# A hybrid decoder step on one core: the prologue's load order, tile order and slot order are rearranged

### What does this kernel compute?

```python
xn = rmsnorm(x, norm_in)                       # x * rsqrt(mean(x*x) + eps) * norm_in
h = einsum('btd,dc->btc', xn, w_in)            # columns: q, f, i, z (8 heads of 128 each), then the attention branch
q = silu(q_a); sig = sigmoid(f_a)
f = lb + (1 - lb) * sig; k = (1 - lb) * (1 - sig); logf = log(f)   # lb from softmax of lb_logits
o, S_new = hgrn2(q, k, v=i_a, logf, S)         # chunked gated recurrence, one per head
ha = rmsnorm(o, a_gnorm) * silu(z_a)
hb = sliding_window_attention(...) * silu(z_b)
merged = sigmoid(g_a) * (ha @ w_pa) + sigmoid(g_b) * (hb @ w_pb)
y = rmsnorm(x + merged @ w_out, norm_final)
```

### Which lines change?

The norm row is loaded directly after token tile 0. The loads of the q weights go ahead of token tile 3, and the z weights, now in buffers of their own (`wz_raw`, `wz_h`, `wz_l`, in memory that is used later for `ha`), go ahead of tile 6. The rounded and the remaining halves of the first three tiles are made in the order a0 a1 a2 b0 b1 b2 rather than tile by tile. The squares of tiles 0, 1 and 2 come ahead of the rounding of the f weights, and the small operations for `lb` move behind the scaling of tile 2. The rounding of the q weights moves from VectorE to GpSimd, and that of the z weights too. TensorE takes the slots by group of tokens, f0 q0 z0 f1 q1 z1 f2 q2 z2, instead of f0 q0 f1 q1 f2 q2 z0 z1 z2; the first f slot has no transposes within it. The i weights of head 0 are rounded when slot q2 is done.

```diff
--- before.py
+++ after.py
@@ -85,8 +85,8 @@
-        return (self.i * self.per + (self.first + k), (self.first + k) % 2,
-                self.i * (self.per // 2) + (self.first + k) // 2)
+        n = self.first + k
+        return (self.i * self.per + n, n % 2, self.i * (self.per // 2) + n // 2 - (1 if n > 2 and n % 2 == 0 else 0))
@@ -100,9 +100,10 @@
-    arrival = [("in", 0), ("in", 1), ("in", 2), ("turned", 0), ("turned", 1), ("turned", 2), ("in", 3)]
-    arrival += [x for t in range(4, NC + 1) for x in (("in", t), ("turned", t - 1))] + [("turned", NC)]
-    per_tile = lambda first, second: [f"{s}{t}" for kind, t in arrival for s in (first if kind == "in" else second)]
+    arrival = [("in", 0), ("in", 1), ("in", 2)] + [(half, t) for half in "ab" for t in range(3)] + [("in", t) for t in (3, 4, 5)]
+    arrival += [x for t in range(3, NC - 2) for x in (("a", t), ("b", t), ("in", t + 3))] + [(half, t) for t in range(NC - 2, NC + 1) for half in "ab"]
+    per_tile = lambda names, turned, first=0, last=None: [s for kind, t in arrival[first:last]
+                                                          for s in ([f"{x}{t}" for x in names] if kind == "in" else [f"{turned}_{kind}{t}"])]
...
@@ -207,6 +208,11 @@
+        wz_raw = sb("wz_raw", [P, KT, P], where=mg_area)
+        wz_h = sb("wz_h", [P, KT, P], F32R, where=mg_area)
+        wz_l = sb("wz_l", [P, KT, P], F32R, where=mg_area)
+        mg_area.close()
+
...
@@ -384,8 +391,9 @@
-        first_bank = {("f", 0): pj[0], ("q", 0): pj[1], ("f", 1): pj[2], ("q", 1): ps_e, ("f", 2): ps_a, ("q", 2): ps_b}
-        first_slot = {("f", g): 2 * g + 1 for g in range(SLOTS)} | {("q", g): 2 * g + 2 for g in range(SLOTS)}
+        first_bank = {("f", 0): pj[0], ("q", 0): pj[1], ("z", 0): ps_e, ("f", 1): pj[2], ("q", 1): ps_a, ("z", 1): ps_b,
+                      ("f", 2): ps_c, ("q", 2): ps_d, ("z", 2): pj[2]}
+        first_slot = {(by, g): 3 * g + n + 1 for n, by in enumerate("fqz") for g in range(SLOTS)}
@@ -409,19 +417,20 @@
+            sp.dma_start(g_row[:], norm_in.to_broadcast([P, D])).then_inc(g_loaded, 16)
             sp.dma_start(ident[:], c_ident).then_inc(consts_loaded, 16)
             sp.dma_start(rows[0:16, :], lb_logits.rearrange("l (h p) -> (l h) p", p=P)).then_inc(consts_loaded, 16)
             sp.dma_start(rows[16:17, :], a_gnorm).then_inc(consts_loaded, 16)
             load_tokens(1)
-            sp.dma_start(g_row[:], norm_in.to_broadcast([P, D])).then_inc(g_loaded, 16)
             load_tokens(2)
             load(pro(0), w_in_v, OFF["f"])
-            load_tokens(3)
-            load_tokens(4)
             load(pro(1), w_in_v, OFF["q"])
-            for t in range(5, NC + 1):
+            for t in (3, 4, 5):
                 load_tokens(t)
-            load(pro(2), w_in_v, OFF["z"])
+            for r in range(2):
+                sp.dma_start(wz_raw[:, 4 * r:4 * r + 4, :], w_in_v[:, 4 * r:4 * r + 4, OFF["z"]:OFF["z"] + P]).then_inc(wz_loaded, 16)
+            for t in range(6, NC + 1):
+                load_tokens(t)
@@ -576,8 +585,14 @@
-            for n in range(3):
-                split_lo(pro(n))
+            split_lo(pro(0))
+            g.wait_ge(w_loaded[1], 32)
+            g.tensor_copy(w_h[1][:], w_raw[1][:]).then_inc(w_hi_ready, 1)
+            split_lo(pro(1))
+            g.wait_ge(wz_loaded, 32)
+            g.tensor_copy(wz_h[:], wz_raw[:]).then_inc(w_hi_ready, 1)
+            g.wait_ge(w_hi_ready, 3)
+            g.tensor_tensor(wz_l[:], wz_raw[:], wz_h[:].bitcast(F32), ALU.subtract).then_inc(w_lo_ready, 1)
...
@@ -664,13 +676,17 @@
+                    if t == 0:
+                        a.wait_ge(dve_done, dve.at(pr, "lbd1"))
+                        a.activation(lbt[:, 0, :], lbt[:, 0, :], ACT.Exp).then_inc(act_done, act.tick(pr, "lb0"))
+                        a.activation(lbt[:, 1, :], lbt[:, 1, :], ACT.Exp).then_inc(act_done, act.tick(pr, "lb1"))
+                    if t == 2:
+                        split_hi(pro(0))
                 else:
-                    for n, (bank, s) in enumerate(turn_banks(t)):
-                        a.wait_ge(pe_done, pe.at(pr, f"x{s}{t}"))
-                        a.activation(xn_h[:, 4 * n:4 * n + 4, t * P:t * P + tile_rows(t)], bank[:].rearrange("p (k t) -> p k t", k=4)[:, :, 0:tile_rows(t)],
-                                     ACT.Copy).then_inc(act_done, act.tick(pr, f"hi_{s}{t}"))
-                    if t == 0:
-                        split_hi(pro(0))
+                    n, bank = "ab".index(kind), turn_banks(t)["ab".index(kind)][0]
+                    a.wait_ge(pe_done, pe.at(pr, f"x{kind}{t}"))
+                    a.activation(xn_h[:, 4 * n:4 * n + 4, t * P:t * P + tile_rows(t)], bank[:].rearrange("p (k t) -> p k t", k=4)[:, :, 0:tile_rows(t)],
+                                 ACT.Copy).then_inc(act_done, act.tick(pr, f"hi_{kind}{t}"))
@@ -704,9 +720,10 @@
+            a.wait_ge(slot_done, first_slot["q", 2])
             split_hi(head_blocks(0)(0))
             for g in range(SLOTS):
-                sig(pr, "sigz", 7 + g, g, zs)
+                first_sig("sigz", g, zs)
@@ -1025,11 +1042,12 @@
-                n, p, _ = pro("fq".index(name))
+                n = "fqz".index(name)
                 tile, bank = min(3 * g + 2, NC), first_bank[name, g]
                 t.wait_ge(w_hi_ready, n + 1)
                 t.wait_ge(w_lo_ready, n + 1)
-                passes = ((w_h[p], xn_h), (w_h[p], xn_l), (w_l[p], xn_h))
+                hi, lo = (w_h + [wz_h])[n], (w_l + [wz_l])[n]
+                passes = ((hi, xn_h), (hi, xn_l), (lo, xn_h))
@@ -1043,15 +1061,18 @@
-            first_slot_of("f", 0, {4: 3})
-            first_slot_of("q", 0, {2: 4, 7: 5})
-            first_slot_of("f", 1, {5: 6})
-            first_slot_of("q", 1, {2: 7, 7: 8})
+            first_slot_of("f", 0, {})
+            first_slot_of("q", 0, {1: 3, 4: 4, 7: 5})
+            first_slot_of("z", 0, {4: 6})
+            first_slot_of("f", 1, {2: 7, 6: 8})
+            t.wait_ge(act_done, act.at(pr, "hi_b7"))
+            t.wait_ge(dve_done, dve.at(pr, "lo_b7"))
+            first_slot_of("q", 1, {})
+            first_slot_of("z", 1, {})
             first_slot_of("f", 2, {})
             first_slot_of("q", 2, {})
-            for g, free in enumerate(((act_done, act, "sf0"), (dve_done, dve, "q0"), (act_done, act, "sf1"))):
-                t.wait_ge(free[0], free[1].at(pr, free[2]))
-                slot(pro(2), g)
+            t.wait_ge(act_done, act.at(pr, "sf1"))
+            first_slot_of("z", 2, {})
@@ -1074,7 +1095,10 @@
-                    t.wait_ge(dve_done, dve.at(prev, f"z{g}"))
+                    if is_first(i) and g == 0:
+                        t.wait_ge(act_done, act.at(prev, "sf0"))
+                    else:
+                        t.wait_ge(dve_done, dve.at(prev, "q0" if is_first(i) and g == 1 else f"z{g}"))
...
@@ -1399,16 +1426,14 @@
+                    if t == 2:
+                        lower_bounds()
                     continue
-                for n, (bank, s) in enumerate(turn_banks(t)):
-                    v.wait_ge(act_done, act.at(pr, f"hi_{s}{t}"))
-                    at = (slice(None), slice(4 * n, 4 * n + 4), slice(t * P, t * P + tile_rows(t)))
-                    tt(xn_l[at], bank[:].rearrange("p (k t) -> p k t", k=4)[:, :, 0:tile_rows(t)], xn_h[at].bitcast(F32),
-                       ALU.subtract).then_inc(dve_done, dve.tick(pr, f"lo_{s}{t}"))
-                if t == 2:
-                    v.wait_ge(w_loaded[1], 32)
-                    v.wait_ge(w_hi_ready, 1)
-                    v.tensor_copy(w_h[1][:], w_raw[1][:]).then_inc(w_hi_ready, 1)
+                n, bank = "ab".index(kind), turn_banks(t)["ab".index(kind)][0]
+                v.wait_ge(act_done, act.at(pr, f"hi_{kind}{t}"))
+                at = (slice(None), slice(4 * n, 4 * n + 4), slice(t * P, t * P + tile_rows(t)))
+                tt(xn_l[at], bank[:].rearrange("p (k t) -> p k t", k=4)[:, :, 0:tile_rows(t)], xn_h[at].bitcast(F32),
+                   ALU.subtract).then_inc(dve_done, dve.tick(pr, f"lo_{kind}{t}"))
...
@@ -1482,9 +1507,6 @@
-            v.wait_ge(w_loaded[0], 64)
-            v.wait_ge(slot_done, first_slot["f", 2])
-            v.tensor_copy(w_h[0][:], w_raw[0][:]).then_inc(w_hi_ready, 1)
```

More of the change, by code:

```diff
@@ L120, in hybrid_step @@
     act = Steps([
-        ("pro", ["lb0", "lb1"] + per_tile(["ss", "ln", "rstd"], ["hi_a", "hi_b"])
+        ("pro", per_tile(["ss", "ln", "rstd"], "hi", 0, 1) + ["lb0", "lb1"] + per_tile(["ss", "ln", "rstd"], "hi", 1)
          + ["sf0", "sf1", "sigq0", "sigq1", "sf2", "lnf", "sigq2"] + each_slot("sigz"), 1, 0),
@@ L143, in hybrid_step @@
     dve = Steps([
-        ("pro", ["par", "lbm", "lbd0", "lbd1", "lbs", "lbr", "lb", "oml", "noml", "mean"] + per_tile(["xn"], ["lo_a", "lo_b"])
+        ("pro", ["par", "lbm", "lbd0", "lbd1"] + per_tile(["xn"], "lo", 0, 3) + ["lbs", "lbr", "lb", "oml", "noml", "mean"] + per_tile(["xn"], "lo", 3)
```

(17 more changed lines are left out.)

### What did one profiled run look like?

One profiled execution on the slowest core, in us unless ns is written; L12 is line 12 of the kernel. 1 busy time (PEld: TensorE's weight loads), 2 busy tenths in 40 slices (PEclk: granted clock), 3 DMA queues, 4 the chain that ended last, 5 costly groups with the idle time before them and its releaser, 6 DMA issues.

```text
span 1286.4 us, 23229 instructions
## 1 busy us (share of the span) xinstructions
PE 1257.7 (98%) x9180; PEld 1207.7 (94%) x9180; DVE 595.3 (46%) x1256; ACT 516.3 (40%) x1017; POOL 257.0 (20%) x119
## 2 busy tenths in 40 slices
PE   5999999999999999999999999999999999999998
PEld 5999999999999999899999999999999999999885
DVE  6756757585647665500000255566665103435222
ACT  6553544535353633611111355555555224114111
POOL 1131312132221312122122210111110122333000
PEclk9999999999999999999999999999999999999999
DMA  6212130212212121211113211111100212331330
GB/s 202 70 36 66 36 82 18 82 34 66 63 53 67 35 66 36 66 46 36 49 49 70 71 33 33 33 33 33 33 17 26 68 49 50 83 81 51 113 119 37
DMA packets 137137, 73.65 MB, mean 57 GB/s; under 512 B 37569, under 2 KB 133522, under 8 KB 137074
## 3 DMA queue, kind: packets, MB, share of 16 engines
q1 hardware_dynamic: 137090, 73.01, 20.6%
HBM read 63.79 MB, written 10.22 MB: 58 GB/s over the span
## 4 chain that ended last, share of the span: by engine, by line
PE 58%; DVE 0%; ACT 0%; issue 0%; ACTq 0%
PE pj L987 40%; PE pj L1003 4%; PE pj L1351 3%; PE ps_a L1351 1%; PE ps_e L1351 1%; PE ps_a L1210 1%; PE ps_e L1248 1%; PE ps_d L1248 1%; PE ps_c L1210 1%; PE ps_b L1351 1%; PE ps_d L1351 1%; PE ps_c L1351 1%; PE ps_c L1235 1%; PE ps_b L1235 1%; PE ps_a L1235 0%; PE ps_e L1235 0%
## 5 line engine op out<-in xcount | busy, mean ns | idle before, releaser
L987 PE MATMUL pj<-xn_h,w_h 128*128 128x352 f32 x1656 | 541.4, 327 | 1.3 <-ACT sgb L893 1.3
L987 PE MATMUL pj<-xn_h,w_l 128*128 128x352 f32 x1656 | 532.7, 322 | 0.0
L987 PE MATMUL pj<-xn_l,w_h 128*128 128x352 f32 x1656 | 532.0, 321 | 0.0
L575 POOL TENSOR_TENSOR w_l<-w_raw,w_h 128x1024 fp32r<-128x1024 f32 x82 | 199.3, 2431 | 776.8 <-ACT w_h L647 748.3
L987 PEld LDWEIGHTS pj<-xn_h,w_h 128*128 128x128 f32 x1656 | 311.3, 188 | 9.0 <-DVE stat L1657 3.0
L987 PEld LDWEIGHTS pj<-xn_l,w_h 128*128 128x128 f32 x1656 | 312.2, 189 | 0.3
L987 PEld LDWEIGHTS pj<-xn_h,w_l 128*128 128x128 f32 x1656 | 311.5, 188 | 0.0
L647 ACT ACTIVATE w_h<-w_raw 128x1024 fp32r<-128x1024 f32 x80 | 84.3, 1054 | 116.7 <-PE pj L987 100.6
L1604 DVE TENSOR_TENSOR mg<-sg,pj 128x352 f32 (+1 forms) x24 | 12.4, 521 | 153.2 <-PE pj L987 150.3
L860 ACT ACTIVATE scores<-scores,stat 128x256 f32<-128x256 f32 (+1 forms) x128 | 61.4, 481 | 0.0
L987 PE MATMUL pj<-hl_l,w_h 128*128 128x352 f32 x168 | 54.2, 323 | 0.0
(11 more groups left out here) (407 smaller groups left out, 2094.9 us busy)
## 6 DMA issues: line engine op xcount, KB each, us to landing
w_raw<-in_w_in_dram SPq DMA_DIRECT2D x132, 256.0 KB, 3.4
x_t<-in_x_prompt_dram SPq DMA_DIRECT2D x8, 512.0 KB, 8.5
s<-in_state_hgrn_dram SPq DMA_DIRECT2D x8, 512.0 KB, 4.3
out_dram<-s SPq DMA_DIRECT2D x8, 512.0 KB, 3.2
w_raw<-in_w_pa_dram SPq DMA_DIRECT2D x16, 256.0 KB, 3.0
w_raw<-in_w_pb_dram SPq DMA_DIRECT2D x16, 256.0 KB, 4.4
wo_raw<-in_w_out_dram SPq DMA_DIRECT2D x8, 512.0 KB, 3.8
x_o<-in_x_prompt_dram SPq DMA_DIRECT2D x8, 512.0 KB, 4.6
```

Source lines behind the costliest of these rows:

```text
L575: g.tensor_tensor(w_l[p][:], w_raw[p][:], w_h[p][:].bitcast(F32), ALU.subtract).then_inc(w_lo_ready, 1)
L987: mm = nc.tensor.matmul(pj[g][:, 0:W], w[:, kt, :], x[:, kt, span(g)], start=(kt == 0 and m == 0), stop=(kt == KT - 1 and m == 2))
```

### What were the times without the change?

| | before |
|---|---|
| median of 3 runs | 1285.66 us |
| lowest, highest | 1283.58, 1286.31 us |
| span of the profiled execution | 1286.4 us |
| TensorE busy | 1257.7 us (98%) |
| VectorE, ScalarE, GpSimd busy | 46%, 40%, 20% |
| ScalarE copy of a weight block to `w_h` (L647), mean | 1054 ns |
| GpSimd subtraction for `w_l` (L575), mean | 2431 ns |
| one matmul of a slot, mean | 321 to 327 ns |

### What was expected?

TensorE, busy for 98% of the span, was taken to set the end. Gains of 0.7 and 4.4 us less costs of 1.5, 0.7 and 0.7 us gave 2.2 us gained: 1283.4 us predicted, range 1280.0 to 1287.0.

### What happened to the run time?

New time over old: 1.0047, so close to no change.

The changed kernel takes 1291.13 us, the median of 4 runs (1290.40 to 1292.15), beside 1285.89 us of 4 runs of the kernel before. The ratio is 1.0047, with a 95% interval of 1.0034 to 1.0061. Timed again on one chip beside the kernel before, it takes 1288.60 us (10 runs, 1287.74 to 1291.91) against 1285.55 us (13 runs), ratio 1.0029 (1.0019 to 1.0040). It is slower by 3 to 5 us.

A forecast was written before the change was run, and what follows sets the result against it.

The forecast's parts named there:

- Start: Before the first f slot: norm row loaded second frees tile 0 sooner; first f matmul about 0.7 us earlier, no more.
- Gap and low clock: Before tile 3: undivided f slot covers most of TensorE's 2.47 us gap, low clock mostly goes; 4.4 us removed.
- New gaps by tiles 3 to 5: Tiles 3 to 5, normalised beside five back-to-back GpSimd operations: new gaps estimated to cost 1.5 us.
- Low clock in the f slot: In the prologue: f matmuls run at the low clock after a thinner start, costing 0.7 us.
- End of the prologue: Last q slot: i weights' buffer frees only one 3.8 us slot before the end; new wait of about 0.7 us.
- The way to the other side: Prologue: VectorE held through five GpSimd operations, tile 3 some 4 us late, clock falls; 1287.5 us; slower by over 0.2%: 0.14.

### Why was the prediction wrong?

**The main cause.** The six small VectorE operations for the lower bounds were moved behind the scaling of tile 2. There they run beside GpSimd's weight operations and are held by them: 5.9 us (12.16 to 18.03 us) in place of 1.0 us. The rests of the first three tiles wait behind them, TensorE stands idle 5.6 us before its first f matmul, which comes at 19.97 us (20.85 us in a second trace) against 17.31 and 16.86 us in the two traces of the kernel before, and it then runs 13 to 20 matmuls at the low clock, starts 0.29 us apart instead of 0.16. With one added wait that lets GpSimd begin only when the six are done, the first f matmul came at 16.10 us and the kernel took 1286.12 us, ratio to before 1.0006 (0.9995 to 1.0018), against 1.0029 and 1.0047 for the changed kernel.

A second cost stands beside it, two new waits at head 0 of 2.5 us together. In the two first traces the removed gap and the late start about cancel (last z sigmoid at 62.45 and 62.67 us), and the difference arises at head 0; of the 7.1 us between the two second traces 4.4 us stand ahead of that sigmoid (58.17 and 62.60 us) and 2.7 us behind it. With the added wait the waits at head 0 stay and the time is still that of the kernel before. No run had the hold removed by that wait and the old slot order together.

The Trainium skill, page SBUF — State Buffer, section "SBUF: two separate sides", says that a VectorE operation with two SBUF inputs or in a two-port mode and a GpSimd operation take one port pair in turn, each for its whole length. The trace agrees: the sum of two inputs and the one-input `noml` end with the GpSimd operation beside them (14.48 and 14.46 us, 17.91 and 17.87 us; that `noml` ran in a two-port mode is not shown), while the reciprocal took its usual 0.20 us inside a GpSimd copy, and the rests, which read a PSUM bank, took 0.68 us beside GpSimd throughout.

**Start: "the first f matmul about 0.7 us earlier".** This is the step that failed. The loads did more than was said (first scaling at 6.74 us instead of 9.71), and tile 2's transposes ended at 14.38 us instead of 16.22. But the sum put the six operations that had been moved between those tiles and their rests on VectorE at nothing, and the matmul came 2.7 us later. With the six moved behind tile 5 it came at 15.05 us, 1.8 to 2.3 us ahead of the two traces of the kernel before: more than forecast, though TensorE then lost 1.8 us before tile 5 and about 1.6 us at the low clock behind it.

**Gap and low clock: 4.4 us removed.** The gap of 2.47 us before tile 3 and the low clock behind it did vanish, but they were not a fixed cost of the kernel before. In a second trace of it the gap was 0.20 us with no low clock in the slots, and the third copy of v stood at 69.62 us instead of 73.89. There VectorE's scaling of tile 3 began 0.11 us before the GpSimd subtraction and not 0.04 us after it. The term was read from one execution at the long end: its span was 1286.4 us, the mean span of 27 others 1283.5. It seemed within 0.1% of the median only because a span was set beside times. In every profiled run here the time is 1.8 us above the span (1291.54 us beside 1289.7), so that execution took about 1288.2 us, more than any of the three times known of the kernel before (1283.58 to 1286.31 us).

**New gaps by tiles 3 to 5: 1.5 us.** In the changed kernel there were none: with the late start the scalings began at 21.55 us, when GpSimd was all but done, and took 3.7 us. With the small operations behind tile 5 they took 7.1 us and TensorE waited 1.8 us; with the wait added to GpSimd they took 8.3 us and TensorE did not wait for them. VectorE is held as forecast; whether TensorE pays hangs on how far it has come.

**Low clock in the f slot: 0.7 us.** It was 1.7 to 2.7 us (13 and 20 matmuls, 0.13 us each above the usual distance). The hold is not all of this: with GpSimd made to wait, TensorE idled only 1.4 us before the slot, the clock had not risen since the start, and 10 matmuls were still slow, 1.4 us. With the small operations behind tile 5 none was.

**End of the prologue: 0.7 us for the i weights.** The profile has 0.87 us, but the terms named do not give 0.7: logarithm, table load, sigmoid, copy and subtraction (1.27, 1.28, 0.46, 1.05 and 2.4 us) make 6.5 us, 2.7 us more than the slot of 3.8. The wait was short because the logarithm, from 56.79 us, and the start of the table load, from 58.07 us, still ran beside the last q slot, whose last matmul began at 58.46 us. That the number nearly fits is in part luck. Missed was a second wait of 1.31 us on the third i slot: the logarithm is later relative to the slots, so VectorE's exponents and the z2 product behind them are too, and two of the exponent operations were held by GpSimd (2.9 us each instead of 1.2 and 0.7). By matmul starts the two waits cost 2.5 us. Restoring the old slot order removed them and brought a wait of 1.8 us before the second f slot, which z0 had covered (3.1 us with the small operations moved behind tile 5 too). The time with the old order, 1288.06 us, is not told apart from the changed kernel's.

**The way to the other side** was named as VectorE held through GpSimd's five operations, at 1287.5 us. That is the right mechanism, within a chance of 0.14 for slower, but placed on tile 3; it struck the small operations ahead of the first slot. (The forecast itself, 1285.66 less 2.2, is 1283.5 and not 1283.4, which changes nothing.)

**What stays open.** From trace to trace the third copy of v moves by 7.1 us (69.62 to 76.75 in the second traces of both), while the mean span differs by 4.1 us in the job that timed both. The two traces of the changed kernel are of its longer executions (spans of 1286.0 to 1290.4 us were seen), the second one of the kernel before is of its shorter. With the old slot order the hold was 3.6 us; how often it is that short in the changed kernel was not traced.

### What carries over to other kernels?

Before moving a small VectorE operation, look at what GpSimd does at the new place: it can then last as long as the GpSimd operation beside it, 2.3 us instead of 0.16 here, and everything behind it in VectorE's order pays. If two engines meet within a tenth of a microsecond, one trace shows only one outcome; compare its span with the unprofiled times before a term is taken from it. When a reordering removes a wait, ask which other wait it was covering: here each slot order bared one of about 2 us.

### What did the runs show of the hardware?

An operation's order of arrival decided who paid: GpSimd's subtraction took 2.37 us when it began first and 3.43 us when VectorE's scaling had begun 0.11 us earlier. In all eight traces four transposes take about 1.06 us at first and 0.60 us later, so by its pace TensorE begins at the low clock, although the records show 1.00 there. In the first trace of the changed kernel, and with GpSimd made to wait, the last transposes before the first slot still took 1.06 us: there the slow matmuls show a clock that had not risen yet. In the second trace of the changed kernel and with the old slot order they took 0.78 and 0.60 us, and the clock fell while TensorE idled 5.9 and 4.3 us. Later in the prologue it was low after gaps of 2.5 us (kernel before, first trace) and 3.1 us (small operations moved and old slot order together), and after one of 1.8 us (small operations moved), but not after another of 1.8 us (old slot order) or one of 1.95 us (the two together). Once it had risen, no gap of 1.5 us or less up to head 0 lowered it, among them the two at head 0.

The clock also fell near 524 us, in seven of the eight traces, and near 1016 us, in all of them but for different lengths of time. The wait of 2.52 us ahead of the first place is the same each time and the falls are not. Windows of 12 and 18 us there, first of the kernel before, then of the changed one:

```profile
518.00:530.00 12.00, 9.48 (x47) 8.86 (x47) 9.49 (x11) 11.91 (x16) 0.00 (x0) 0.86 0.32 89
1008.00:1026.00 18.00, 17.18 (x118) 16.02 (x117) 1.10 (x2) 4.93 (x8) 2.37 (x1) 0.91 0.10 30
```

```profile
518.00:530.00 12.00, 9.48 (x59) 8.86 (x58) 8.20 (x12) 10.75 (x16) 0.00 (x0) 1.00 0.32 89
1008.00:1026.00 18.00, 17.18 (x108) 15.82 (x107) 1.82 (x6) 4.46 (x7) 2.35 (x1) 0.81 0.12 35
```

The granted clock is 0.86 against 1.00 over 12 us in the first stretch, 0.91 against 0.81 over 18 us in the second. Between the wait near 523 us and one of 0.82 us near 1012 us the kernel before takes 488.8 us and the changed one 487.5; from there to the end 274.7 and 276.4 us: 1.3 us one way and 1.7 us the other. And the granted clock is not the whole story: from 20 to 30 us the first trace of the changed kernel shows 1.00 while its matmuls start 0.29 us apart.

```profile
20.00:30.00 10.00, 10.00 (x50) 9.96 (x51) 6.49 (x8) 2.64 (x7) 1.68 (x1) 1.00 0.02 6
```
